# Expert numbers by wide instructions, and a head routed every 7 picks

**Profile.** One profiled execution on the slowest core, in us unless ns is written; L12 is line 12 of the kernel. 1 busy time (PEld: TensorE's weight loads), 2 busy tenths in 40 slices (PEclk: granted clock), 3 DMA queues, 4 the chain that ended last, 5 costly groups with the idle time before them and its releaser, 6 DMA issues.

```text
span 547.8 us, 7106 instructions; the slowest of 8 cores (539.2 to 547.8 us)
## 1 busy us (share of the span) xinstructions
PE 412.2 (75%) x2377; PEld 215.4 (39%) x2377; DVE 358.3 (65%) x1093; ACT 180.8 (33%) x538; POOL 194.9 (36%) x178
## 2 busy tenths in 40 slices
PE   3449999997997699435528378777899877887983
PEld 1246556446993233101102023322355544545531
DVE  5742687434957999689999899977233333433385
ACT  1000162102217225422623635444333234343241
POOL 8700000000342534636335155408524544444401
PEclk9998888887887679957778579885899999999897
DMA  8999998899897998999999999938999999999961
GB/s 251 326 321 319 342 338 270 279 301 340 272 304 272 284 326 302 313 340 342 340 342 319 332 316 330 332 152 238 322 340 336 339 342 304 339 323 349 340 238 38
DMA packets 29413, 166.48 MB, mean 304 GB/s; under 512 B 8635, under 2 KB 9147, under 8 KB 10137
## 3 DMA queue, kind: packets, MB, share of 16 engines
q0 software_dynamic: 20976, 120.77, 65.7%
q1 hardware_dynamic: 7056, 45.04, 24.8%
q10 hardware_dynamic: 1344, 0.20, 0.2%
HBM read 195.73 MB, written 0.52 MB: 358 GB/s over the span
## 4 chain that ended last, share of the span: by engine, by line
PE 42%; DVE 30%; DMA 12%; issue 7%; ACT 5%; another core or an unknown queue 1%; POOL 1%; POOLq 0%; SPq 0%; DVEq 0%; ACTq 0%
PE ps L834 9%; PE ps L796 7%; PE ps L696 6%; DMA w_ada_pieces<-in_w_ada_dram 5%; DVE w_in_then_mix_then_wpq L1218 5%; PE ps L915 4%; DVE z L1183 4%; DMA w_out_then_wpq<-in_uv_dram,expert_u 4%; DMA w_ada_pieces<-in_uv_dram,expert_u 4%; DVE w_ada_pieces L1218 3%; PE ps L754 3%; DVE w_out_then_wpq L1218 3%; PE ps L868 3%; PE ps L659 2%; DVE early L1248 2%
## 5 line engine op out<-in xcount | busy, mean ns | idle before, releaser
L834 PE MATMUL ps<-w_out_then_wpq,diag 64*64 64x512 f32 x240 | 63.0, 731 | 27.5 <-ACT diag L452 25.8
L834 PE MATMUL ps<-w_ada_pieces,diag 64*64 64x512 f32 x256 | 55.4, 700 | 25.0 <-ACT diag L452 22.1
L438 POOL DMA_INDIRECT w_ada_pieces<-in_uv_dram,expert_u x34 | 40.4, 1189 | 84.6 <-DVE expert_u L1158 32.4
L834 PE MATMUL ps<-w_in_then_mix_then_wpq,diag 64*64 64x512 f32 x352 | 56.5, 682 | 17.4 <-ACT diag L452 8.9
L545 ACT ACTIVATE act_u<-hid 128x1 f32<-128x1 f32 x128 | 25.4, 198 | 128.6 <-DVE w_ada_pieces L1218 45.0
L438 POOL DMA_INDIRECT w_in_then_mix_then_wpq<-in_uv_dram,expert_u x45 | 53.2, 1182 | 39.1 <-PE ps L915 21.0
L438 POOL DMA_INDIRECT w_out_then_wpq<-in_uv_dram,expert_u x31 | 36.1, 1166 | 49.5 <-PE ps L834 18.1
L1016 DVE SCALAR_TENSOR_TENSOR early<-w_ada_pieces,c_act,early 128x1024 f32<-128x1024 f32 x29 | 37.3, 1287 | 5.8 <-DMA w_ada_pieces<-in_w_ada_dram 4.8
L452 ACT ACTIVATE weight<-act_u,gates 128x1 f32<-128x1 f32 x128 | 37.7, 294 | 4.2
L452 ACT ACTIVATE early<-ps 128x1024 f32<-128x1024 f32 (+1 forms) x28 | 25.2, 899 | 33.8 <-PE ps L652 22.7
L1218 DVE SCALAR_TENSOR_TENSOR w_ada_pieces<-w_ada_pieces,score 128x1024 f32<-128x1024 f32 x17 | 20.7, 1223 | 22.9 <-DMA w_ada_pieces<-in_uv_dram,expert_u 22.2
(11 more groups left out here) (267 smaller groups left out, 828.3 us busy)
## 6 DMA issues: line engine op xcount, KB each, us to landing
w_ada_pieces<-in_w_ada_dram SPq DMA_DIRECT2D x20, 1024.0 KB, 11.1
w_in_then_mix_then_wpq<-in_w_pq_dram SPq DMA_DIRECT2D x5, 1024.0 KB, 13.2
w_out_then_wpq<-in_w_out_dram SPq DMA_DIRECT2D x2, 2048.0 KB, 31.3
w_in_then_mix_then_wpq<-in_w_qkv_dram SPq DMA_DIRECT2D x4, 768.0 KB, 18.5
w_ada_pieces<-in_w_pq_dram SPq DMA_DIRECT2D x3, 1024.0 KB, 20.2
w_out_then_wpq<-in_w_ada_dram SPq DMA_DIRECT2D x3, 1024.0 KB, 23.5
w_in_then_mix_then_wpq<-in_w_pin_dram SPq DMA_DIRECT2D x1, 2048.0 KB, 27.4
early<-in_xT_dram SPq DMA_DIRECT2D x1, 1024.0 KB, 14.5
```

The costliest lines, as they stand in the source:

```text
L438: pool.indirect_dma_start(slots[slot], None, d["uv"], bass.IndirectOffsetOnAxis(ap=expert_u[:, k:k + 1], axis=0), bounds_check=KEYS * KEYS ...
L834: last = mm(bank(4 + 2 * c + half)[home, :], tile_diag[rows_r, (k + c) % 8, :], slot[rows_r, D + half * NB:D + (half + 1) * NB], start=(k ...
```

**Starting point.**

| | before |
|---|---|
| median of 3 runs | 547.55 us (546.64 to 552.92) |
| the profiled execution's own time | 549.61 us |
| its span on the slowest core (core 5) | 547.8 us (all cores 539.2 to 547.8) |
| VectorE (DVE) busy | 358.3 us (65%) |
| TensorE (PE) busy | 412.2 us (75%) |
| gathers (q0) | 120.77 MB in 144 indirect gathers |

**Reference program.**

```python
q = (h @ w_pq).reshape(B, S, PEER_HEADS, 2, PEER_HALF)          # 8 heads
s1 = einsum('bshc,kc->bshk', q[..., 0, :], peer_k1)             # 128 keys each
s2 = einsum('bshc,kc->bshk', q[..., 1, :], peer_k2)
v1, i1 = top_k(s1, 16);  v2, i2 = top_k(s2, 16)
comb = (v1[..., :, None] + v2[..., None, :]).reshape(B, S, PEER_HEADS, 256)
vals, flat = top_k(comb, 16)
e = take(i1, flat // 16) * 128 + take(i2, flat % 16)            # expert numbers
g = softmax(vals)
# for each token, over its 128 (head, pick) pairs k:
hid = einsum('td,tkd->tk', xc, peer_u[ec])
act = gelu(hid) * gc
out = einsum('tk,tkd->td', act, peer_v[ec])
```

**Modification.** For the first two picks of a head (`FIRST` is 2) the lookup stays. The numbers of the other 14 come from one comparison, one product and one sum over 14 x 61 elements. Heads 2 to 7 are routed every 7 picks; what follows the routing stands 6 picks earlier, and the hot rows start ahead of pick 80 in place of 82.

```diff
--- before.py
+++ after.py
@@ -78,31 +78,31 @@
 
 HOT = 16
 RING = 15
-NORM_AT = 75
+NORM_AT = 69
 PICK, HOT_ROWS, MOD = "pick", "hot rows", "modulation"
 MOD_AFTER = (7, 7, 9, 9)
 GATE_AT = MOD_AFTER[-1] + 4
-HOT_FROM, HOT_PAIRS = 82, 19
+HOT_FROM, HOT_PAIRS = 80, 20
 HOT_BEFORE = tuple(HOT_FROM + 2 * (HOT_PAIRS * c // HOT) for c in range(HOT))
 HIDDEN_LAG, HOT_GELU_LAG, HOT_DOWN_LAG = 1, 2, 3
 EARLY_ROUTES, SECOND_ROUTE = 2, 3
-ROUTE_AFTER = dict(zip(range(EARLY_ROUTES, PEER_HEADS), (8, 16, 24, 32, 40, 48)))
-SOFT_AFTER = {21: (2, 3), 37: (4, 5), 50: (6, 7)}
-SHARE_AFTER = {23: (2, 3), 39: (4, 5), 51: (6, 7)}
-HALVES_AFTER, TURN_AT, SPREAD_FROM = 51, 53, 55
+ROUTE_AFTER = dict(zip(range(EARLY_ROUTES, PEER_HEADS), (8, 15, 22, 29, 36, 43)))
+SOFT_AFTER = {19: (2, 3), 33: (4, 5), 45: (6, 7)}
+SHARE_AFTER = {21: (2, 3), 35: (4, 5), 46: (6, 7)}
+HALVES_AFTER, TURN_AT, SPREAD_FROM = 46, 47, 49
 PAIRS_BY_QUERY = {7: 4}
 PICKS_BY_QUERY = 2 * sum(PAIRS_BY_QUERY.values())
 SOFT_BY_QUERY = {3: 0}
 ORDER_OF = (0, 16)
 HEADS_EACH = PEER_HEADS // len(ORDER_OF)
-H2_AT = 49
+H2_AT = 43
 H2_PICKS = HEADS_EACH * TOPK
 BATCH, GROUP = 4, 32
 BATCHES, GROUPS, PER_GROUP = P // BATCH, P // GROUP, GROUP // BATCH
 ROW_BUFS = 4
 STRIP = P // 4
 PER_TURN, TURNS = 4, BATCHES // 4
-HOT_ROWS_AT = 73
+HOT_ROWS_AT = 67
 COLD = float(KEYS * KEYS)
 
 
@@ -1179,14 +1179,16 @@
                     lo = hi
                 chain.wait()
                 chain.link(V.tensor_copy(pos_f[:, :], pos_u[:, :]))
-                for k in range(TOPK):
+                for k in range(FIRST):
                     last = V.scalar_tensor_tensor(picked[:, k, :], count, pos_f[:, k:k + 1], cand_e[:, :], ALU.is_equal, ALU.mult,
                                                   accum_out=expert_f[:, h, k:k + 1])
-                    if k == FIRST - 1:
-                        chain.link(last)
-                        V.tensor_copy(expert_u[:, h * TOPK:h * TOPK + 1], expert_f[:, h, 0:1])
-                        crossed_index(h, slice(1, FIRST)).then_inc(route_ready, 1)
-                chain.link(last)
+                chain.step(last)
+                shape, others = [P, TOPK - FIRST, CAND], picked[:, FIRST:TOPK, :]
+                chain.link(V.tensor_tensor(others, count.unsqueeze(1).to_broadcast(shape), pos_f[:, FIRST:TOPK].unsqueeze(2).to_broadcast(shape), ALU.is_equal))
+                V.tensor_copy(expert_u[:, h * TOPK:h * TOPK + 1], expert_f[:, h, 0:1])
+                crossed_index(h, slice(1, FIRST)).then_inc(route_ready, 1)
+                chain.link(V.tensor_tensor(others, others, cand_e[:, :].unsqueeze(1).to_broadcast(shape), ALU.mult))
+                chain.link(V.tensor_reduce(expert_f[:, h, FIRST:TOPK], others, AX.X, ALU.add))
                 if h == PEER_HEADS - 1:
                     for part in range(2):
                         for to, other in halves_of:
```

**Forecast.** It took VectorE as almost always busy in the routing and the spreading behind it, and DMA as setting the pace behind the pause. The sum -6.9 + 5.0 = -1.9 us gave about 545.5 us, range 539.5 to 550 us.

**Effect.** New time over old: 1.0034, so close to no change.

The kernel after takes 549.43 us (median of 42 runs, 546.97 to 567.5), the kernel before 547.34 us (42 runs, 545.27 to 552.92). The ratio is 1.0034, 95% interval 1.0019 to 1.0048: slower by about 1.9 us (0.0034 x 547.34).

A forecast was written before the change was run, and what follows sets the result against it.

The forecast's parts named there:

- The first term: Pause ahead of the hot rows: their numbers come after pick 67, six picks sooner, so it ends 6.9 us earlier.
- almost always busy: Routing and the spreading behind it: VectorE has almost no idle time; no size in us was given.
- The second term: Behind the pause: hot rows ahead of pick 80, not 82, leave two more picks to gather, 2.5 us each, costing 5 us.
- its way to a slower kernel: Routing: VectorE frees slots more slowly, DMA runs dry, first gathers and wide instructions cost more; about 552 us.
- The lookups: Each head's routing: three wide instructions of about 1.0 us replace fourteen narrow lookups of 3.0 us, gaining nothing.
- The late release of picks 0 and 1: Each head's routing: picks 0 and 1 are released 1 us later, which the ring hides.

**Why the prediction was wrong.**

**The cause.** The kernel came out 0.34% slower because the schedule constants moved ScalarE's three copies of h2 (3.08 us; the tokens' vectors, first needed at pick 64) from behind the softmax of heads 6 and 7 to ahead of it. VectorE, from whose queue the hot row numbers come, waited 4.43 us for that softmax on every core, where it had waited 1.45 us. With the two calls swapped back in the kernel after, and nothing else changed, it ran at 0.9973 of the kernel before (0.9954 to 0.9992) in place of 1.0034. That ratio is from another chip; there, two kernels that kept the copies first ran at 1.0018 and 1.0045. The same swap made in the kernel before took it to 1.0068 (1.0032 to 1.0104).

**The step that failed.** The forecast was a gain of 1.9 us: the hot row numbers come six picks sooner, which takes 6.9 us off the pause of the transfers ahead of the hot rows, less 5 us for two more picks behind it. The first term counted VectorE's work and not its waits; it took VectorE for "almost always busy", where it stood idle for 10.8 us of the 184.8 us from pick 8 to the end of the hot row numbers. The work did shrink as forecast: from the dot product of pick 8 to the hot row numbers VectorE was busy for 167.4 us, and for 174.1 us before. But the numbers came only 4.3 us sooner, as the wait for the softmax grew by 3.0 us. The diff and ScalarE's loop show it without a trace: H2_AT goes from 49 to 43, which is six picks, and the last softmax from 50 to 45, which is five; the copies run behind pick H2_AT + 2, so both land behind pick 45, where the loop has the copies first. With the softmax put first the numbers came 7.7 us sooner than in the old schedule on the same chip.

**The second term** had about the right size by luck. From the hot row numbers to the last gather it took 6.0 us longer (152.3 to 158.3 us), where 5 us were forecast for two picks. But with the hot rows put back ahead of pick 82 it still took 158.1 us, at most 1.4 us less than a kernel with them ahead of pick 80 on the same chip, and the last gather went out no sooner. What took its place is that the pause moved to the routing of head 7: of DMA time, 8.2 us lost ahead of the hot rows became 1.5 us, and 0.9 us lost between 295 and 315 us became 6.6 us. So 5.7 of the 6.7 us won at one place were lost at the other. The forecast had this only as its way to a slower kernel ("DMA runs dry while routing"), and gave its own sum no term for it.

**What the wait costs.** In the old schedule, the copies put ahead of the softmax raised the lost DMA time between 190 and 500 us to 15.7 us, against 12.5 us in the old schedule with the wide lookups alone. In the new one it was 10.3 us with the softmax first, and 13.3 and 12.5 us in two kernels with the copies first. So the longer wait, 3.0 us, was hardly hidden: it came out as 2.2 to 3.2 us of idle transfers, at least half of it while head 7 is routed.

**What held.** The lookups: three instructions of 1.05 us for fourteen narrow ones that took 3.0 us, 0.1 us more for a head. The kernel before with the wide lookups alone ran at 0.9979 (0.9958 to 0.9999), and the new schedule with narrow lookups at 1.0045 (1.002 to 1.0069), so they are not what made it slower. The late release of picks 0 and 1 was hidden, as forecast: on one chip, the new schedule with narrow lookups issued its first gather at 132.9 us and began the dot product of pick 8 at 166.0 us, and with wide ones at 133.1 and 166.0 us (medians of the cores).

**What the schedule is worth.** With the softmax first the kernel reached 0.9973, and the wide lookups in the old schedule 0.9979. The two intervals overlap, so by time no gain from routing every 7 picks is shown. In the traces the hot row numbers come 7.7 us sooner (341.9 against 349.5 us, medians of eight cores on one chip), and the last gather 2.8 us sooner (499.1 against 501.9 us): for the rest, the transfers that would have filled the pause lack free slots during the routing.

**Left open.** Why the wide lookups may be 1 us faster although VectorE spends 0.1 us more for a head. That a head every 7 picks itself opens the new pause is read from the issue times of the gathers and from the lost DMA time of each trace (5.8 us between 285 and 315 us even with the softmax first, 1.2 us in the old schedule); no run changed the spacing alone.

**What to carry to other kernels.**

When a schedule is shifted by constants, write down for each engine the order of the calls that it gives, before and after: events moved by six and by five steps can change places in an engine's queue, and a copy that was free becomes a wait for the engine that sets the pace. A pause of the transfers closed at one place is a gain only if the ring holds enough issued work at the places ahead of it: here 6.7 us were won at one and 5.7 us lost at another. Add up the lost DMA time over the whole stretch, not at the pause alone. And read a difference of a few tenths of a per cent from the medians of all cores, not from the slowest core of one profile.

**What the runs showed of the hardware.**

Now and then VectorE stood still for 1 to 3 us where the profile names no engine of its core: 2.74 and 2.08 us on core 5 of the kernel before, 2.39 us on core 6 of the kernel after with the hot rows ahead of pick 82, 1.60 us on core 4 of the kernel after with narrow lookups, 2.69 and 1.76 us on cores 1 and 3 of the kernel before with the copies ahead of the softmax, and 1.95 us on core 0 of the kernel after with the softmax first and the hot rows ahead of pick 82. The other cores had none of this kind above 1 us between 120 and 370 us. What they waited for is not known. On the slowest core of the kernel before these stalls were longer than the whole effect of the change.
